# Finer waits and a half-by-half order for the transposed activations behind a LayerNorm

## The diff under test

The queries' three helpers get an order of banks as an argument: by halves of the features, that is block 0 first half, block 1 first half, block 0 second half, block 1 second half. Their products wait for the first two banks ahead of chunk 0, and for all four ahead of chunk 4, in the first group of products of a pair. The input projection keeps its order, and its products of piece n (the half n of the features) wait for the block's bank n. `TB` is 4, `KD` is 8; `xt_low.at(l, i)` is the count of XTl banks.

```diff
+        def by_block(tbs):
+            return [(tb, h) for tb in tbs for h in range(2)]
+
+        def by_half(tbs):
+            return [(tb, h) for h in range(2) for tb in tbs]
...
-            def xt_parts(tbs, banks, at):
-                for i in range(2 * len(tbs)):
-                    tb, h = tbs[i // 2], i % 2
+            def xt_parts(tbs, banks, at, order=by_block):
+                for i, (tb, h) in enumerate(order(tbs)):
...
-                xt_parts([0, 1], [4, 5, 6, 7], lambda n: xt_bank.at(l, TB + n))
+                xt_parts([0, 1], [4, 5, 6, 7], lambda n: xt_bank.at(l, TB + n), by_half)
                 root(root_in.at(l, 4), slice(2, 4))
-                xt_parts([2, 3], [4, 5, 6, 7], lambda n: xt_bank.at(l, 2 * TB + n))
+                xt_parts([2, 3], [4, 5, 6, 7], lambda n: xt_bank.at(l, 2 * TB + n), by_half)
...
-            def low_parts(tbs, banks, at):
+            def low_parts(tbs, banks, at, order=by_block):
...
-                    low_parts([2 * pair, 2 * pair + 1], [4, 5, 6, 7], lambda n: xt_high.at(l, TB + TB * pair + n))
+                    low_parts([2 * pair, 2 * pair + 1], [4, 5, 6, 7], lambda n: xt_high.at(l, TB + TB * pair + n),
+                              by_half)
...
-            def turn_x(tbs, banks, normed, low=None):
+            def turn_x(tbs, banks, normed, low=None, order=by_block):
...
-                            pe.wait_ge(xt_low.sem, xt_low.at(l, 2 * tb + 2 - TB))
+                            pe.wait_ge(xt_low.sem, xt_low.at(l, 2 * tb + 1 + n - TB))
...
                     turn_x(tbs, [4, 5, 6, 7], lambda n: x_normed.at(l, n),
-                           None if pair == 0 else lambda i: xt_low.at(l, TB + i + 1))
-                    pe.wait_ge(xt_low.sem, xt_low.at(l, 2 * TB + TB * pair))
+                           None if pair == 0 else lambda i: xt_low.at(l, TB + i + 1), by_half)
...
                             for k in range(KD):
+                                if h == 0 and f == 0 and k % (KD // 2) == 0:
+                                    pe.wait_ge(xt_low.sem, xt_low.at(l, TB + TB * pair + 2 + k // 2))
```

## What the kernel has to compute

```python
x = layer_norm(x, ln0_g, ln0_b)                      # x: 512 tokens x 1024 features
for l in range(2):
    h = x @ w_in[l]                                  # reads x through its transpose
    ...
    x = layer_norm(ALPHA * x + mixed @ w_out[l], ln1_g[l], ln1_b[l])
    q = x @ peer_w_query[l]                          # 1024 -> 8 heads x 256: "the queries"
    ...                                              # key scores, top 16, experts
    x = layer_norm(ALPHA * x + y_p, ln2_g[l], ln2_b[l])
```

## Where the time went without the edit

| what | value |
|---|---|
| time, median of 3 runs | 3875.3 us (3873.57 to 3876.29) |
| the profiled execution's own time | 3876.34 us |
| its span | 3874.5 us |
| PE (TensorE matmul) busy | 3766.6 us, 97% |
| DVE (VectorE) busy | 2300.3 us, 59% |
| POOL (GpSimd) busy | 2331.1 us, 60% |
| ACT (ScalarE) busy | 800.3 us, 21% |
| chain that ended last | PE 90%, DVE 6%, POOL 2%, issue 2% |
| mean granted TensorE clock | 0.989 |

### Profiler output for the unedited kernel

How to read it: one execution, slowest core, us unless ns; L and a number is a source line. 1 busy time by engine, 2 the same in 40 slices (tenths; PEclk the granted TensorE clock), 3 DMA queues, 4 the chain that set the end, 5 groups by cost and what they waited for, 6 DMA issues and landing times.

```text
span 3874.5 us, 53827 instructions
## 1 busy us (share of the span) xinstructions
PE 3766.6 (97%) x19024; PEld 3129.1 (81%) x19024; DVE 2300.3 (59%) x3945; ACT 800.3 (21%) x1361; POOL 2331.1 (60%) x1204
## 2 busy tenths in 40 slices
PE   6999999999999999999989999999999999999998
PEld 5778887888888888888877798878888888888886
DVE  7544998993777422222375559989847773222224
ACT  1551112452111110101015411125411111101101
POOL 5344577335777766666654455753377776666664
PEclk9999999999999999999989999999999999999999
DMA  4112234887555433333221222358865543333332
GB/s 147 55 66 88 99 140 138 243 248 252 194 195 186 150 120 119 120 129 119 87 89 66 77 87 101 139 166 241 248 246 185 205 184 130 120 130 119 115 115 74
DMA packets 229056, 555.03 MB, mean 143 GB/s; under 512 B 10048, under 2 KB 141376, under 8 KB 179392
## 3 DMA queue, kind: packets, MB, share of 16 engines
q1 hardware_dynamic: 46656, 335.57, 24.1%
q10 hardware_dynamic: 182272, 217.75, 16.9%
HBM read 446.32 MB, written 106.95 MB: 143 GB/s over the span
## 4 chain that ended last, share of the span: by engine, by line
PE 90%; DVE 6%; POOL 2%; issue 2%; ACT 0%; DMA 0%; POOLq 0%; DVEq 0%; ACTq 0%; SPq 0%
PE bank L1127 28%; PE bank L1128 28%; PE bank L1129 28%; PE bank L1448 2%; PE bank L1449 2%; POOL part_l L374 1%; POOL part_h L385 1%; PE bank L1253 1%; PE bank L1406 1%; PE bank L1241 1%; PE bank L1232 0%; DVE XTl L913 0%; DVE qkv L801 0%; PE bank L1233 0%; DVE turn L804 0%
## 5 line engine op out<-in xcount | busy, mean ns | idle before, releaser
L374 POOL TENSOR_TENSOR part_l<-landing,part_h 128x1024 fp32r<-128x1024 f32 x632 | 1627.1, 2577 | 374.2 <-ACT part_h L639 326.7
L385 POOL TENSOR_SCALAR part_h<-landing 128x1024 fp32r<-128x1024 f32 x564 | 707.8, 1255 | 1123.2 <-PE bank L1129 870.6
L1127 PE MATMUL bank<-XTh,part_h 128*128 128x512 f32 (+1 forms) x2688 | 1051.5, 391 | 15.4 <-DVE XTl L755 7.7
L1128 PE MATMUL bank<-XTl,part_h 128*128 128x512 f32 (+1 forms) x2688 | 1037.5, 386 | 0.0
L1129 PE MATMUL bank<-XTh,part_l 128*128 128x512 f32 (+1 forms) x2688 | 1037.1, 386 | 0.0
L1127 PE MATMUL bank<-part_h,Wh 128*128 128x512 f32 x2048 | 796.9, 389 | 0.9 <-POOL part_l L374 0.9
L1128 PE MATMUL bank<-part_l,Wh 128*128 128x512 f32 x2048 | 796.7, 389 | 0.0
L1129 PE MATMUL bank<-part_h,Wl 128*128 128x512 f32 x2048 | 796.7, 389 | 0.0
L1076 DVE TENSOR_TENSOR X<-X,bank 128x512 f32<-128x512 f32 x480 | 307.7, 682 | 549.9 <-PE bank L1129 549.9
L1127 PEld LDWEIGHTS bank<-XTh,part_h 128*128 128x128 f32 x2688 | 508.1, 189 | 117.3 <-issue 7.8
L1129 PEld LDWEIGHTS bank<-XTh,part_l 128*128 128x128 f32 x2688 | 508.0, 189 | 101.7
(11 more groups left out here) (167 smaller groups left out, 3582.6 us busy)
## 6 DMA issues: line engine op xcount, KB each, us to landing
landing<-stream SPq DMA_DIRECT2D x316, 1024.0 KB, 4.8
dense_gates<-spill ACTq DMA_DIRECT2D x32, 2048.0 KB, 9.3
gate<-dense_gates ACTq DMA_DIRECT2D x64, 1024.0 KB, 4.8
early_acts<-early ACTq DMA_DIRECT2D x144, 256.0 KB, 2.2
acts_in<-early_acts ACTq DMA_DIRECT2D x36, 1024.0 KB, 7.5
LNP<-ln ACTq DMA_DIRECT2D x5, 1024.0 KB, 4.9
X<-x SPq DMA_DIRECT2D x4, 512.0 KB, 9.7
keyT<-keys ACTq DMA_DIRECT2D x2, 1024.0 KB, 5.5
```

Of the source, the lines that this page charges most:

```text
L374: nc.gpsimd.tensor_tensor(part_l[s][:, w], landing[s][:, w], part_h[s][:, w].bitcast(F32), ALU.subtract).then_inc(split.sem, 1)
L385: nc.gpsimd.tensor_scalar(part_h[s][:, w], landing[s][:, w], 1.0, 0.0, ALU.mult, ALU.add).then_inc(high_part.sem, 1)
L1127: nc.tensor.matmul(dst, sth, mvh, start=first, stop=False)
L1128: nc.tensor.matmul(dst, sth, mvl, start=False, stop=False)
```

## Timing with the edit

About level: a run takes 0.22% less time than it did.

| | before | after |
|---|---|---|
| time, median of 17 runs each, taken side by side | 3874.91 us (3872.75 to 3876.85) | 3866.09 us (3864.03 to 3867.3) |
| the profiled execution's own time | 3876.34 us | 3864.03 us |
| its span | 3874.5 us | 3862.2 us |
| PE busy | 3766.6 us | 3761.4 us |
| mean granted TensorE clock | 0.989 | 0.991 |

The ratio is 0.9978 with a 95% interval from 0.9971 to 0.9984: the kernel became 8.8 us faster, 0.22%, with 6.2 to 11.2 us inside the interval. The two profiled spans differ by more, 12.3 us. About 2 us of that lie ahead of anything that the change touches: the second token block's first transposes, with no product before them, start at 23.11 us before and at 20.93 us after.

A forecast was written before the change was run, and what follows sets the result against it. The prediction took TensorE, busy 97% of the span, to bound the kernel. Waits of 1.2 + 2.5 + 1.5 = 5.2 us, plus 1 us of clock, gave 3869 us, range 3864 to 3873.

The forecast's parts named there:

- 5.2 us of waits: Shorter TensorE waits for XTl: 1.2 us at the input projection, 2.5 at layer 0's queries, 1.5 at layer 1's.
- the clock's term: Behind the queries' second-pair gaps: shorter gaps may give back 0 to 3.4 us of lost granted clock; counted as 1 us.
- The 1.2 us for the input projection: Second pair of the input projection: product waits for one bank instead of two, 0.6 us saved at each of two places.
- Layer 0's queries: Both pairs start 1.24 us earlier, 2.5 us together, as the second token block's LayerNorm ends 1.2 us ahead of the transposes.
- The 1.5 us for layer 1's queries: Both pairs together; an earlier TensorE transposes one bank, then waits for VectorE's LayerNorm, mostly losing the first pair's gain.
- The way to slower: At four query pairs each gap splits in two, clock falls longer: 8 us slower, 3884 us; slower by over 0.2%: 0.03.

## Review

### Why the prediction was near, and which term was off

The main cause: by the medians over half of the 8.8 us is TensorE's clock, not the waits. Before the change TensorE stood idle for 1.9 us ahead of the queries' products, four times; behind three of these gaps its granted clock fell to half speed for long enough to bring 8 us to a mean of 0.79, 1.7 us lost each. With the gaps cut to 1.0 us and less the clock stayed at 1.00. When the gaps were only filled with needless transposes, and nothing began earlier, the kernel was 4.95 us faster (1.9 to 8.9 us inside the interval), and the clock was 1.00 behind all four; with the queries' part of the change alone it was 7.6 us faster, so the earlier start there is worth some 2.7 us. The projection's part alone was 1.05 us faster by the medians, which its interval (0.9987 to 1.0005) doesn't separate from zero.

Point by point:

- Forecast: 3869 us, 6.3 us faster, most likely (0.65) within 0.2%. Measured: 3866.09 us, inside the range of 3864 to 3873 but 0.22% faster, just past that bound (0.16 to 0.29% by the interval). The forecast added 5.2 us of waits and 1 us of clock; the runs show about 3.8 us of waits (2.7 and 1.05) and about 5 us of clock. That the total came so near is in part luck: the waits were put 1.4 us too high and the clock 4 us too low.
- **The step that failed is the clock's term, of which the forecast counted 1 us.** It saw the fall behind layer 0's second gap (0.79, 1.7 us) but allowed a return only at the two second pairs, 0 to 3.4 us, and then took about a third of it. Of twelve gaps of 1.9 us ahead of the queries' products in three traces (the kernel before, the kernel with the projection's finer wait alone, and the one with the new order of banks but the old waits) eleven are followed by a stretch at 0.79; of the twelve stretches behind shorter gaps in the same places (the whole change, its part at the queries alone, the filled gaps), none. The shorter gaps gave back all of it, at the first pairs too.
- The 1.2 us for the input projection, whose products now wait for one bank instead of two, was right in mechanism: both waits of 0.7 us are gone from the trace. Its size, 1.05 us, is not told apart from zero.
- Layer 0's queries were put at 2.5 us, on the ground that the second pair's LayerNorm ended 1.2 us before TensorE came. It gave 1.4 us of waits: 20.76 us became 17.88, 2.88 shorter, of which 1.48 are the faster clock under the first pair's products. That clock, 1.48 us, and the earlier start, 1.27 us, made TensorE 2.75 us early. The slack was 1.24 us, and by halves the last token block is needed only a quarter of the transposes later, some 0.5 us; the remaining 1.0 us is the new gap for the LayerNorm. The two terms were added as if they did not meet.
- The 1.5 us for layer 1's queries, where the LayerNorm was to eat most of one pair's gain, was right: 19.28 us became 17.88, 1.40 us, with a new wait of 1.01 us for the LayerNorm, as the forecast said.
- The way to slower, in which each gap split in two lets the clock fall for longer, did not come: the second pair's gap did split, into 1.0 and 0.53 us, and the clock stayed at 1.00 behind both.

What now sets the stretch is VectorE. The chain of waits after the change, layer 1's queries (start us, us, what):

```profile
2263.47 1.28 DVE XTl L761 x2
...
2269.15 2.29 DVE rs L732
2271.66 1.30 DVE X L751
2272.98 1.28 DVE X L753
2274.26 1.21 DVE X L751
2275.49 1.30 DVE X L753
2276.83 0.67 PE bank L1147 x4
```

It runs from the first pair's subtractions through the second pair's LayerNorm to its transposes, and TensorE's matmuls between are not in it. One link is odd: line 732 works on two numbers a partition and takes 2.27 us, where its neighbour takes 0.16 and its own median over 14 executions is 0.17, and it ends with a subtraction of GpSimd (2269.00 + 2.40 = 2271.40). First VectorE's timeline, then GpSimd's:

```profile
2268.95 0.16 DVE L731 TENSOR_TENSOR rs<-rs 128x2 f32<-128x2 f32 x1
2269.15 2.27 DVE L732 TENSOR_SCALAR rs<-rs 128x2 f32<-128x2 f32 x1
```

```profile
2269.00 2.40 POOL L382 TENSOR_TENSOR part_l<-landing,part_h 128x1024 fp32r<-128x1024 f32 x1
```

The Trainium skill, page "SBUF — State Buffer", section "Who interferes with whom", says that a VectorE `tensor_scalar` can enter a mode that shares ports with GpSimd, and that whichever of the two issues second is then blocked until the other is done. The two rows agree with it; no run moved the GpSimd instruction to test it.

### What to carry to other kernels

A wait of TensorE can cost more than its length: read the granted clock in the stretch behind each idle gap, not only the idle time, because the busy share stays full while the matmuls run at half speed. To learn what part of a gap's price is the clock, fill the gap with work that is thrown away and change nothing else. When two gains are added, ask whether the first one makes an engine early enough to meet a chain that had slack before, here the LayerNorm of the second pair.

### What the runs showed of the hardware

A gap of 1.9 us ahead of the queries' products, behind 1.9 us of transposes, was followed by a fall of the clock in 11 of 12 cases; gaps of 0.35 to 1.03 us in the same places were not, in 12 of 12 stretches. The length of a gap is not shown to be all of it: elsewhere in the kernel before, four waits of 1.67 to 1.69 us were followed by 8 us at 1.00, two of them behind 1.95 us of small products. Whether the length or the work ahead sets them apart was not tested.

The matmuls show the fall. Behind layer 0's second gap in the kernel before they start 0.12 us apart, and from about 1 us later 0.21 us apart:

```profile
371.77 0.28 PE L1128 MATMUL bank<-XTl,part_h 128*128 128x256 f32 x1
371.89 0.28 PE L1129 MATMUL bank<-XTh,part_l 128*128 128x256 f32 x1
...
373.01 0.41 PE L1128 MATMUL bank<-XTl,part_h 128*128 128x256 f32 x1
373.22 0.41 PE L1129 MATMUL bank<-XTh,part_l 128*128 128x256 f32 x1
```

So the fall comes behind the gap, while TensorE is busy again: the granted clock is 1.00 from 371.55 to 372.50 us and 0.52 from there to 375.90. The Trainium skill, page "TensorE: Matmul & The Clock Gate", section "What's actually happening", says that the clock has two levels, 1.2 and 2.4 GHz, set by how busy the engine has lately been; the granted clocks of 1.00 and 0.52 agree with the levels, and the filled gaps with the cause. With transposes in the gaps, whose result nobody reads, the clock stayed at 1.00 behind all four.
